# Moving the second eviction and the last combining step of seven-product jobs, and one more job per feed-forward layer in seven products

## The edit

It does three things. In each of the four feed-forward layers the second up job of the first chunk is done with seven products. The second of the two sums that evict a seven-product job (`s_sum` with `h` = 1) is put one matmul step later, so that it comes behind what the next job's first step asks of VectorE, the low part of its third weight unit (`A22`). And `combine(u, 1)` is put behind the low part of the second unit (`S1 S2`) instead of that of the first (`A11 A12`).

```diff
@@ -403,7 +403,7 @@
 SEVEN = ("ffn_gate", "ffn_up")
-FIRST_SEVEN = ()
+FIRST_SEVEN = ("ffn_up",)
@@ -618,7 +618,10 @@
                 if jb == 4 and i >= 5:
                     h = i - 5
-                    later = [("s_sum", job, h, (P, Q)[h])]
+                    if h == 0:
+                        later = [("s_sum", job, h, P)]
+                    else:
+                        soon.append((1, ("s_sum", job, h, Q)))
                     soon += [(1 + 2 * h, ("s_act", job, h)), (3 + 2 * h, ("s_low", job, h))]
@@ -654,8 +657,8 @@
         out.append(e)
-        if first and e[0] == "split_low":
-            out.append(("combine", u, 1))
+        if u is not None and plan.units[u].kind == "S1 S2" and e[0] == "split_low":
+            out.append(("combine", u - 1, 1))
     return out, plan
```

## The program it belongs to

```python
def _swiglu(x, w_in, w_out):
    gu = x @ w_in
    return (jax.nn.silu(gu[..., :D_FF]) * gu[..., D_FF:]) @ w_out

for i in range(DEPTH):          # 4 layers
    ...                         # mixer: x = x + mix @ w_o[i]
    x = x + _swiglu(_rmsnorm(x, g_ffn[i]), w_ffn_in[i], w_ffn_out[i])
```

## The kernel as it stood

| | |
|---|---|
| time, median of 3 runs | 3516.12 us (3514.73 to 3516.15) |
| the profiled execution's own time | 3516.2 us |
| its span in the profile | 3514.5 us |
| TensorE (PE) busy | 3477.9 us, 99% |
| weight loads (PEld), beside the matmuls | 2972.9 us, 85% |
| VectorE (DVE) busy | 2323.3 us, 66% |
| ScalarE (ACT) busy | 1503.2 us, 43% |
| GpSimd (POOL) busy | 352.6 us, 10% |
| chain of work that ended last | PE 93%, DVE 4%, ACT 1% |

### Its profile

How to read it: one execution, slowest core, us unless ns; L and a number is a source line. 1 busy time by engine, 2 the same in 40 slices (tenths; PEclk the granted TensorE clock), 3 DMA queues, 4 the chain that set the end, 5 groups by cost and what they waited for, 6 DMA issues and landing times.

```text
span 3514.5 us, 57187 instructions
## 1 busy us (share of the span) xinstructions
PE 3477.9 (99%) x24350; PEld 2972.9 (85%) x24350; DVE 2323.3 (66%) x3170; ACT 1503.2 (43%) x2367; POOL 352.6 (10%) x323
## 2 busy tenths in 40 slices
PE   9999999999999999999999999999999999999998
PEld 8887999877799987889987888998887777888887
DVE  5446788645688865478874558888667777655444
ACT  5435444444444443344444444445433333633222
POOL 2012111100111111111110211013000000010000
PEclk9999999999999999999999999999999999999999
DMA  7212233321333332323332223333422222543232
GB/s 235 74 58 93 93 100 103 107 65 57 97 97 97 102 114 78 103 91 96 109 102 79 66 78 96 107 95 101 124 62 80 83 60 71 189 122 100 91 100 74
DMA packets 325344, 338.07 MB, mean 96 GB/s; under 512 B 12000, under 2 KB 306146, under 8 KB 324834
## 3 DMA queue, kind: packets, MB, share of 16 engines
q1 hardware_dynamic: 324802, 334.33, 30.6%
q10 hardware_dynamic: 288, 0.09, 0.0%
HBM read 319.69 MB, written 14.68 MB: 95 GB/s over the span
## 4 chain that ended last, share of the span: by engine, by line
PE 93%; DVE 4%; ACT 1%; issue 1%; POOL 1%; ACTq 0%; DVEq 0%; POOLq 0%
PE P L105 91%; PE P L108 2%; DVE lo L126 1%; DVE sP L156 0%; DVE sA L126 0%; DVE rw_S L126 0%; DVE scr L126 0%; POOL acc L126 0%; POOL sP L169 0%; ACTq L173 0%; DVE x L126 0%; DVE ds L134 0%; DVE rw_S L134 0%; DVE rw_k L134 0%; ACT hi L119 0%
## 5 line engine op out<-in xcount | busy, mean ns | idle before, releaser
L105 PE MATMUL P<-aH,lo 128*128 128x512 f32 (+1 forms) x2552 | 928.0, 364 | 3.1 <-DVE q L134 1.4
L105 PE MATMUL P<-aH,hi 128*128 128x512 f32 (+1 forms) x2552 | 904.0, 354 | 0.0
L105 PE MATMUL P<-aL,hi 128*128 128x512 f32 (+1 forms) x2552 | 902.5, 354 | 0.0
L119 ACT ACTIVATE hi<-raw 128x1024 fp32r<-128x1024 f32 (+2 forms) x599 | 583.5, 976 | 603.9 <-PE P L105 600.5
L126 DVE TENSOR_TENSOR lo<-raw,hi 128x1024 fp32r<-128x1024 f32 (+2 forms) x599 | 696.4, 1176 | 134.9 <-ACT hi L119 134.8
L105 PEld LDWEIGHTS P<-aH,lo 128*128 128x128 f32 x2552 | 482.1, 189 | 88.3 <-issue 16.1
L105 PEld LDWEIGHTS P<-aL,hi 128*128 128x128 f32 x2552 | 481.7, 189 | 68.6 <-issue 5.3
L105 PEld LDWEIGHTS P<-aH,hi 128*128 128x128 f32 x2552 | 481.2, 189 | 68.0
L105 PE MATMUL P<-tH,lo 128*128 128x256 f32 x1152 | 327.0, 284 | 2.8 <-DVE lo L126 2.8
L105 PE MATMUL P<-bH,lo 128*128 128x512 f32 x832 | 326.6, 393 | 0.0
L105 PE MATMUL P<-tH,hi 128*128 128x256 f32 x1152 | 325.1, 282 | 0.0
(11 more groups left out here) (340 smaller groups left out, 5539.1 us busy)
## 6 DMA issues: line engine op xcount, KB each, us to landing
raw<-in_w_ffn_in_dram SPq DMA_DIRECT2D x176, 512.0 KB, 3.7
raw<-in_w_in_dram SPq DMA_DIRECT2D x163, 512.0 KB, 3.9
raw_side<-in_w_ffn_out_dram SPq DMA_DIRECT2D x64, 512.0 KB, 3.5
raw<-in_w_ffn_dram SPq DMA_DIRECT2D x62, 512.0 KB, 3.7
raw<-in_w_o_dram SPq DMA_DIRECT2D x26, 512.0 KB, 3.6
raw<-in_w_ffn_out_dram SPq DMA_DIRECT2D x32, 384.0 KB, 3.3
raw<-in_w_mem_kv_dram SPq DMA_DIRECT2D x16, 512.0 KB, 6.2
held_dram<-hold SPq DMA_DIRECT2D x24, 256.0 KB, 2.7
```

Source lines behind the costliest of these rows:

```text
L105: return self.e.matmul(out, l, r, start=start, stop=stop, skip_group_check=skip) if self.e else Nothing()
L119: return self.e.activation(out, in_, func, scale=scale)
```

## Forecast, written ahead of the run

The prediction took TensorE to bound the kernel where the change acts. From 3516.1 us it subtracted 6.0 us (3.2 for columns, 2.8 for waits) and added 1.5 us for VectorE in the second layer: 3511.6 us, between 3507.5 and 3517.0.

## Timing with the edit

The kernel needs nearly the same time, 0.21% more.

The changed kernel takes 3523.11 us (median of 22 runs, 3521.06 to 3524.84) against 3515.38 us for the kernel before, run on the same chips (22 runs, 3513.85 to 3517.64): a ratio of 1.0021, 95% interval 1.0015 to 1.0027. It is slower by 7.7 us, and the predicted range ended at 3517.0 us. The profiled execution took 3522.43 us, its span is 3520.7 us, 6.2 us more than before, and its granted clock is full from 10.9 us to the last matmul.

What follows compares the result with a forecast made beforehand.

Steps and rivals of the forecast that it cites:

- fewer columns, four layers: Second up job of the first chunk: seven products take 10.08 us, not 10.88 us, saving 0.80 us per layer, 3.2 us.
- pair in the chunk of six, four layers: Where two seven-product jobs touch, TensorE's 0.7 us wait for a low weight part disappears in each layer, saving 2.8 us.
- second up job, second layer: First chunk: TensorE waits about 1.3 us for VectorE's first low part, a little more at later units; 1.5 us lost.
- first chunk's new pair, four layers: First chunk: VectorE's added load costs nothing outside the second layer; the first layer was said to have room.
- The other way that the prediction named: VectorE late through first seven-product job and the one touching it, four layers, 3 us each: 3523.6 us; slower: 0.06.

## Afterwards

### Why the prediction was wrong

The prediction was 3511.6 us, a little faster than before, and at most 3517.0 us; the kernel became 7.7 us slower (3523.11 against 3515.38 us). The main cause of the slowdown is a new order between VectorE and ScalarE where one seven-product job follows another directly (a pair; the chunk of six has one in each layer, and the change makes a second one in the first chunk). The moved combining step makes a weight sum of the job's fourth weight unit (`S3 S4`) late; ScalarE's high part of that unit waits for it, and a copy of a finished product out of PSUM, which TensorE needs before its third product, stands ready behind it in ScalarE's order. With that copy, and the next one, put ahead on ScalarE and nothing else altered, the changed kernel takes 3514.44 us in place of 3523.11 us. That takes the loss away; it is no gain over the kernel before (ratio 0.9998, 0.9989 to 1.0007).

In us, the terms of the prediction's sum, and what the profiles show in their place:

| | predicted | found |
|---|---|---|
| fewer columns, four layers | -3.2 | -3.2 |
| pair in the chunk of six, four layers | -2.8 | +2.0 |
| second up job, second layer | +1.5 | +3.2 |
| first chunk's new pair, four layers | 0 | +4.0 |
| sum | -4.5 | +6.0 |

- **The part left out.** The prediction priced two of the three parts of the change and gave the moved combining step no term at all. That part alone makes the kernel before 7.0 us slower (3522.11 against 3515.12 us). TensorE needs the step's result only in the sixth of the seven products; but ScalarE needs it earlier, for a high part that stands ahead of a copy needed in the third, and on VectorE itself the third low part, needed in the third product too, stands behind it. Which of the two ends last depends on the other parts: with the step moved alone TensorE waits 2.02 us for the low part, in the changed kernel 1.35 us for the copy.
- **The copy behind the wait.** In the chunk of six of the first layer ScalarE waits 2.19 us for the combining step, and the copy behind it, ready to be made, comes 2.2 us later than before. The Trainium skill, "TensorE: Matmul & The Clock Gate", section "Architectural detail: the array is 16× 32×32, not 1× 128×128", says that ScalarE and VectorE work through their queues strictly in order; the trace agrees, with the 2.19 us spent in front of a copy whose product was there.
- **A meeting with GpSimd.** In its new place the step starts while GpSimd multiplies and takes 1.77 us instead of 0.69 us. With the multiplication held back until later, the step takes 0.68 us, the wait in the chunk of six falls from 1.35 to 0.26 us, and the time falls to 3518.72 us. In the old order a sum that reads PSUM and SBUF stood in that place and took 0.68 us beside GpSimd. The Trainium skill, "SBUF — State Buffer", section "Who interferes with whom", says that a VectorE instruction with two SBUF inputs contends with a GpSimd instruction that reads SBUF, and one with at most one SBUF input does not; both sides of it agree with these numbers.
- **The second sum behind the third low part.** The prediction read the four waits of 0.7 us rightly, one in each layer's chunk of six, and booked 2.8 us for them. With the second sum moved alone nothing is gained (3515.67 against 3515.12 us): the wait for the low part goes, but the late sum delays an activation on ScalarE, and with it the copy of product two by 1.2 us, and TensorE waits 0.5 us for that copy and some tenths elsewhere. It is the same mechanism a second time, with the same meeting: the low part, put where the sum stood beside GpSimd's multiplication, takes 1.78 us.
- **Fewer columns.** Right: the new up job takes 10.12 us where the plain one took 10.88 us, about 0.8 us in each of four layers.
- **The second layer.** The mechanism was right, VectorE comes late to the new job there, but 1.5 us was too small: 3.2 us are lost. The prediction followed only the first low part, for which it expected 1.3 us (0.61 us of wait, and 0.23 us one unit earlier); the largest wait, 1.63 us, is again for a copy, behind activations that wait 2.77 us for evictions that VectorE does late. Most of the 3.2 us stays in every kernel with the new up job, and 2.2 us with the copies put first.
- **The other layers.** "None in the others" was wrong: the new up job and the next one are a new pair, and each such pair loses 1.2 us where 0.2 us were lost before. With the up job in seven products alone, the sum and the combining step in their old places, the pair loses 0.7 us, and the kernel is 3.2 us slower than before (3518.31 against 3515.12 us).
- **The other way that the prediction named.** It said that the time would end at 3523.6 us if VectorE fell behind through the first two seven-product jobs of every layer, by 3 us each. The number is close to the 3523.11 us measured, but by chance: those two jobs lose about 1 us more than before in three of the layers, 4.2 us in the second, and the chunk of six, which it does not name, loses 0.5 us more in each.

The lost time in the profiles explains 6.0 of the 7.7 us between the medians. Most of the rest lies in which executions were profiled: the one before took 0.8 us more than its kernel's median, the one after 0.7 us less than its own. The parts alone cost 7.0, 0.5 (within the noise) and 3.2 us, together 10.7 us. That the whole costs less is explained only in part: the moved sum takes away some of what the combining step costs (2.2 us lost per layer with it alone, 1.6 us in the changed kernel), and the stretches at lower clock that follow the wait with the combining step alone (about 1.4 us each, in two layers) are not in the changed kernel's profile. No run has the change without the moved combining step, so what that step costs within the whole is not shown directly.

### What to carry to other kernels

Before an operation is moved back in one engine's order, follow its result to every engine that waits for it, and look at what stands behind that wait in program order: a ready copy or activation there is late by as much. The slack of the last consumer says nothing of the first one. And see which operation of another engine the moved one will now run beside: here the same step took 0.69 us in its old place and 1.77 us in the new one.

### What the runs showed of the hardware

After a wait TensorE can also come back slower. With the combining step moved alone, TensorE waits 2.02 us in the chunk of six, restarts at a pace of 0.12 us, and from 604.33 us on its 256-column matmuls follow each other in 0.21 us for about 3 us. The windows of that kernel (from, to, length; busy time and instructions of PE, PEld, DVE, ACT and POOL; granted clock; DMA share, GB/s) show the granted clock at 0.57 of the full one over the four microseconds from 604 to 608 us, and full again after them: the lower of the two levels, 1.2 in place of 2.4 GHz, in part of that stretch.

```profile
604.00:608.00 4.00, 4.00 (x24) 4.00 (x23) 3.15 (x4) 0.57 (x2) 1.30 (x1) 0.57 0.69 220
608.00:612.00 4.00, 4.00 (x36) 4.00 (x35) 2.51 (x3) 3.16 (x4) 0.00 (x0) 1.00 0.29 98
```

The same wait is followed by such a stretch in two of the four layers and not in the other two, and it costs about 1.4 us each time (16 matmuls, 0.09 us each). Behind the waits of up to 1.63 us in the changed kernel's profile the clock stayed full; whether it does in every execution was not seen. A wait of 2 us is not needed for it either: in the kernel before, in the mixer of the second layer, TensorE waits 1.01 and 0.61 us among small matmuls, and in the window from 872 to 876 us the granted clock is 0.62; in the changed kernel's profile it is full at that place.

```profile
872.00:876.00 4.00, 3.94 (x11) 3.17 (x12) 3.82 (x10) 2.98 (x9) 0.00 (x0) 0.62 0.01 2
```
